# The diagonal of the recurrence's scores as feature sums by a matrix of ones

## The edit

VectorE multiplies keys by queries element by element (into `aT`), ScalarE rounds the product to float32r (`diag_high`, in the space of `st`), and VectorE subtracts to get the rest (`diag_low`, in the space of `aT`). TensorE multiplies a 128x128 matrix of ones by the high and the low part, 512 columns at a time, so every row of PSUM holds the sums over features. VectorE takes the diagonal out as before. The `scaled` step that level 0 waits for now comes from the subtraction. A few semaphores are merged (`lb_step`), without effect on the order.

```diff
+            ones = keep("ones", [P, P], F32R, c, "right")
...
                         if L == 0:
                             pe.wait_ge(ro_ready, j + 1)
-                            for c in range(TT):
-                                mm = pe.matmul(ps[:, c * P:(c + 1) * P], hK[:, c * P:(c + 1) * P],
-                                               fQ[:, c * P:(c + 1) * P], start=True, stop=True)
+                            for h in range(2):
+                                at = slice(h * HALF, (h + 1) * HALF)
+                                pe.matmul(bank(h), ones[:, :], diag_high[:, at], start=True, stop=False)
+                                mm = pe.matmul(bank(h), ones[:, :], diag_low[:, at], start=False, stop=True)
...
             def group(n0, advn, func, feature=False, head=None, first_head=False, square_at=()):
+                if head is not None:
+                    act.wait_ge(diag_made, head + 1)
+                    act.activation(diag_high[:, :], aT[:, :], ACT.Copy).then_inc(diag_hi, 1)
                 for o in range(7):
                     evac(n0, advn, o, func)
...
                 link(dve.tensor_scalar(k[:, :, 0, :], f[:, :, 0, :], -1.0, 1.0, ALU.mult, ALU.add))
-                dve.tensor_scalar(k[:, :, 1, :], f[:, :, 1, ::-1], -1.0, 1.0, ALU.mult, ALU.add).then_inc(scaled, 1)
+                link(dve.tensor_scalar(k[:, :, 1, :], f[:, :, 1, ::-1], -1.0, 1.0, ALU.mult, ALU.add))
                 dve.wait_ge(read_done, j + 1)
+                q = fQ[:, :].rearrange("p (a par t) -> p a par t", par=2, t=P)
+                kq = aT[:, :].rearrange("p (a par t) -> p a par t", par=2, t=P)
+                link(dve.tensor_tensor(kq[:, :, 0, :], k[:, :, 0, :], q[:, :, 0, :], ALU.mult))
+                dve.tensor_tensor(kq[:, :, 1, :], k[:, :, 1, ::-1], q[:, :, 1, :], ALU.mult).then_inc(diag_made, 1)
                 link(dve.tensor_tensor(hQ[:, :], fQ[:, :], fF[:, :], ALU.mult))
+                dve.wait_ge(diag_hi, j + 1)
+                dve.tensor_tensor(diag_low[:, :], aT[:, :], diag_high[:, :].bitcast(F32), ALU.subtract).then_inc(scaled, 1)
                 pair_keys(1)
```

More of the change, by code:

```diff
@@ L319, in build @@
             mk = keep("mk", [P, (LEVELS - 1) * HALF], U8, c, "right")
+            ones = keep("ones", [P, P], F32R, c, "right")
             sso = keep("sso", [P, TT], where=c, side="right")
             rso = keep("rso", [P, TT], where=c, side="right")
+        with ExitStack() as c:
+            keep("clear_of_fF_to_tot", [P, 7 * T], where=c, side="right")
+            diag_low = keep("diag_low", [P, T], F32R, c, "right")
+            keep("clear_of_kS", [P, T], where=c, side="right")
+            diag_high = keep("diag_high", [P, T], F32R, c, "right")
         with ExitStack() as c:
@@ L430, in build @@
         proj_stored = [sem(f"proj_stored{s}") for s in range(2)]
-        lb_diff = sem("lb_diff")
-        lb_sig = sem("lb_sig")
-        lb_ready = sem("lb_ready")
+        lb_step = sem("lb_step")
         sig_ready = sem("sig_ready")
@@ L484, in build @@
         cat_loaded = sem("cat_loaded")
+        diag_made = sem("diag_made")
+        diag_hi = sem("diag_hi")
         pool_passed = sem("pool_passed")
@@ L974, in _ @@
             group(2, 0, False, nothing)
+            pe.wait_ge(mask_set, LEVELS)
             pe.nop().then_inc(k_turned, 1)
@@ L1483, in _ @@
             group(0, 0, ACT.Silu, True)
-            act.wait_ge(lb_diff, 1)
-            act.activation(lb[:, 0, :], lb[:, 2, :], ACT.Sigmoid).then_inc(lb_sig, 1)
-            act.wait_ge(lb_ready, 1)
+            act.wait_ge(lb_step, 1)
+            act.activation(lb[:, 0, :], lb[:, 2, :], ACT.Sigmoid).then_inc(lb_step, 1)
+            act.wait_ge(lb_step, 3)
             group(1, 0, ACT.Sigmoid, True)
@@ L1927, in _ @@
             dve.wait_ge(lb_loaded, 16)
-            dve.tensor_tensor(lb[:, 2, :], lbs[:, 0, :], lbs[:, 1, :], ALU.subtract).then_inc(lb_diff, 1)
+            dve.tensor_tensor(lb[:, 2, :], lbs[:, 0, :], lbs[:, 1, :], ALU.subtract).then_inc(lb_step, 1)
             dve.wait_ge(setup_moved, 16)
@@ L1934, in _ @@
                    .then_inc(mask_set, 1)
+            dve.tensor_scalar(ones[:, :], ident[:, :], 0.0, 1.0, ALU.mult, ALU.add).then_inc(mask_set, 1)
             dve.wait_ge(rel_loaded, 16)
@@ L1946, in _ @@
                 split(P_MIX + 4 + q)
-            dve.wait_ge(lb_sig, 1)
-            dve.tensor_scalar(lb[:, 1, :], lb[:, 0, :], -1.0, 1.0, ALU.mult, ALU.add).then_inc(lb_ready, 1)
+            dve.wait_ge(lb_step, 2)
+            dve.tensor_scalar(lb[:, 1, :], lb[:, 0, :], -1.0, 1.0, ALU.mult, ALU.add).then_inc(lb_step, 1)
             for n in (1, 2):
@@ L2058, in read_out @@
                    .then_inc(ro_ready, 1)
-            per_head = 5 + 5 * 7 + 2 * 6
+            per_head = 7 + 5 * 7 + 2 * 6
             dve.wait_ge(ext_stored, 16)
```

## The program it belongs to

```python
f = lb + (1.0 - lb) * jax.nn.sigmoid(hf)      # forget gate
rq = jax.nn.silu(hq); rk = 1.0 - f; rv = hi
...
b = jnp.cumsum(gi, axis=2)                    # gi = log f
diff = b[:, :, :, None, :] - b[:, :, None, :, :]
decay = jnp.exp(jnp.where(causal, diff, -jnp.inf))
scores = jnp.einsum('bhtk,bhsk,bhtsk->bhts', qi, ki, decay)
o = einsum('bhts,bhsv->bhtv', scores, vi) + einsum('bhtk,bhkv->bhtv', qi * exp(b), state)
```

## The kernel as it stood

| what | value |
|---|---|
| time, median of 3 runs | 1889.31 us (1888.82 to 1889.9) |
| profiled execution: time, span | 1889.1 us, 1887.5 us |
| TensorE (PE) busy | 1869.3 us (99%) |
| VectorE (DVE) busy | 1126.6 us (60%) |
| ScalarE (ACT) busy | 676.1 us (36%) |
| GpSimd (POOL) busy | 406.1 us (22%) |
| granted TensorE clock | 1.0 of full speed |

### One profiled run, no edit

How to read it: one execution, slowest core, us unless ns; L and a number is a source line. 1 busy time by engine, 2 the same in 40 slices (tenths; PEclk the granted TensorE clock), 3 DMA queues, 4 the chain that set the end, 5 groups by cost and what they waited for, 6 DMA issues and landing times. The chain is left out here.

```text
span 1887.5 us, 24459 instructions
## 1 busy us (share of the span) xinstructions
PE 1869.3 (99%) x9171; PEld 1545.9 (82%) x9171; DVE 1126.6 (60%) x1591; ACT 676.1 (36%) x1029; POOL 406.1 (22%) x319
## 2 busy tenths in 40 slices
PE   9999999999999999999999999999999999999999
PEld 8888888888888888888888667888888888888887
DVE  6966666665556641156667773377666656655464
ACT  7423323233334533210223663353323333333332
POOL 2043422341103110002222310000434222411030
PEclk9999999999999999999999999999999999999999
DMA  5355444437866433324343410133554454368653
GB/s 182 112 201 184 145 169 161 161 129 253 312 198 191 133 129 122 138 90 139 133 139 111 150 60 1 68 112 112 195 184 151 155 174 148 142 238 309 219 193 139
DMA packets 221341, 296.52 MB, mean 157 GB/s; under 512 B 15377, under 2 KB 117913, under 8 KB 221234
## 3 DMA queue, kind: packets, MB, share of 16 engines
q1 hardware_dynamic: 206752, 262.19, 40.8%
q0 software_dynamic: 6272, 18.14, 2.9%
q10 hardware_dynamic: 8210, 14.75, 2.0%
HBM read 206.13 MB, written 92.56 MB: 158 GB/s over the span
## 5 line engine op out<-in xcount | busy, mean ns | idle before, releaser
L710 PE MATMUL ps<-hThi,whi 128*128 128x512 f32 x888 | 346.6, 390 | 0.2 <-DVE hid L1735 0.2
L712 PE MATMUL ps<-hThi,wlo 128*128 128x512 f32 x888 | 345.6, 389 | 0.0
L711 PE MATMUL ps<-hTlo,whi 128*128 128x512 f32 x888 | 345.6, 389 | 0.0
L710 PE MATMUL ps<-whi 128*128 128x512 f32 x616 | 240.0, 390 | 0.0
L712 PE MATMUL ps<-whi,wlo 128*128 128x512 f32 x616 | 239.7, 389 | 0.0
L711 PE MATMUL ps<-wlo,whi 128*128 128x512 f32 x616 | 239.7, 389 | 0.0
L710 PEld LDWEIGHTS ps<-hThi,whi 128*128 128x128 f32 x888 | 166.7, 188 | 35.1 <-issue 0.9
L712 PEld LDWEIGHTS ps<-hThi,wlo 128*128 128x128 f32 x888 | 166.7, 188 | 34.7
L711 PEld LDWEIGHTS ps<-hTlo,whi 128*128 128x128 f32 x888 | 166.7, 188 | 34.1
L710 PE MATMUL ps<-hXhi,whi 128*128 128x512 f32 x480 | 186.9, 389 | 0.7 <-issue 0.7
L712 PE MATMUL ps<-hXhi,wlo 128*128 128x512 f32 x480 | 186.8, 389 | 0.0
(11 more groups left out here) (218 smaller groups left out, 2827.9 us busy)
## 6 DMA issues: line engine op xcount, KB each, us to landing
hid_scratch<-hid SPq DMA_DIRECT2D x132, 256.0 KB, 3.3
raw<-ffn_w_gate SPq DMA_DIRECT2D x44, 512.0 KB, 3.7
raw<-ffn_w_up SPq DMA_DIRECT2D x44, 512.0 KB, 4.9
wdb<-ffn_w_down SPq DMA_DIRECT2D x44, 512.0 KB, 4.1
wd_scratch<-wdb SPq DMA_DIRECT2D x88, 256.0 KB, 4.3
raw<-hid_scratch SPq DMA_DIRECT2D x80, 256.0 KB, 2.7
rawx<-hid_scratch SPq DMA_DIRECT2D x74, 256.0 KB, 2.8
raw<-w_in SPq DMA_DIRECT2D x28, 512.0 KB, 5.0
```

What stands on the lines that cost most here:

```text
L710: pe.matmul(dst, ahi, bhi, start=first, stop=False, skip_group_check=onto)
L711: pe.matmul(dst, ahi, blo, start=False, stop=False, skip_group_check=onto)
L712: return pe.matmul(dst, alo, bhi, start=False, stop=last, skip_group_check=onto)
```

## Measured

The edit hardly moved the run time (+0.42%).

The changed kernel took 1897.65 us (median of 5 runs, 1895.48 to 1897.7) against 1889.31 us (5 runs, 1888.82 to 1889.95): ratio 1.0042, 95% interval 1.003 to 1.0053, so 8.3 us slower. The profiled execution is the quickest of the five (1895.48 us, span 1893.9 us, 6.4 us longer than before). It shows a granted TensorE clock of 1.0; the four slower runs show 0.997 to 0.999, and that difference is part of the story.

The account below looks back on a forecast made before the run. TensorE was taken as the limit where the change acts, running matmuls back to back. Three heads losing 1.8 us each, less 0.9 us gained in the first, made 4.5 us slower: 1893.8 us, range 1890.6 to 1896.8.

Parts of the forecast that it names:

- the first mechanism: At level 0, half products, rounding and subtraction must come first, about 5.1 us from line 1996's start, so TensorE would stall.
- The saving: TensorE's level 0 block, 1.70 us, becomes 0.92 us and the next matmul loses less: about 0.9 us a head.
- The stall: TensorE at level 0 in heads two to four: waits about 2.7 us, net 1.8 us lost in each.
- the forecast's sum of 4.5 us: Over the four heads: three lose 1.8 us each, the first gains 0.9 us, 4.5 us slower.
- The first head didn't stall, as said: First head: its keys begin 5.7 us ahead of level 0, so no stall and a gain of 0.9 us.
- Later levels keep their distance to TensorE: Levels behind level 0 in each head: claimed to keep their spacing to TensorE, with no cost added to the sum.

## Looking back

### Why the prediction was wrong

The forecast was 1893.8 us in a range of 1890.6 to 1896.8, slower; the kernel took 1897.65 us. The direction and the first mechanism were right, and two further costs were missing. Heads are numbered 1 to 4, and level 0 is the diagonal.

- **The main cause of the loss** is that level 0 now waits for a chain (two half products, ScalarE's rounding, a subtraction) that VectorE starts only after it has read out the previous head's result, on TensorE's path. TensorE stalls 2.3 to 2.4 us in each of three heads. Two runs show that this is it. With the same matmuls on a fixed operand and no chain (the result then lacks the diagonal) the kernel took 1886.59 us, 2.8 us under the kernel before. With the whole chain kept but its products made ahead of the read-out, TensorE didn't wait at level 0 at all, and the kernel took 1887.57 us, level with the kernel before (95% interval of the ratio 0.9983 to 1.0001).
- **The saving** was put at 0.9 us a head and measured 0.86: the block fell from 1.70 to 0.93 us, the next matmul's step from 0.32 to 0.23.
- **The stall** was put at 2.7 us, or 1.8 net of the saving. It measured 2.56 us from start to start, and heads 2 and 3 cost 1.7 us net in the kernel in which little else was left to lose (GpSimd's multiplies held back, TensorE kept busy during the stall). That kernel was 3.9 us slower than before, at 1893.11 us, so the forecast's sum of 4.5 us (three times 1.8 less 0.9) was about that of this kernel, not of the changed one, and in part by luck: its four heads lose 2.9 us, and the other 1.0 us lies outside them and wasn't explained. Head 4 cost only 0.3 us net, not 1.8, since the kernel before already waited 1.7 us there at the later levels, for a product of VectorE that stood beside GpSimd's multiplies; 0.6 us of such waits were left. The first head didn't stall, as said.
- **The step that failed** is "Later levels keep their distance to TensorE", which put the cost behind level 0 at nothing. It left GpSimd out. The chain moved VectorE's work some 2 us later, into GpSimd's two multiplies of the gate, of 2.4 us each. When VectorE's subtraction started first, the copies of the level 1 keys behind it took 5.0 instead of 0.6 us and TensorE waited 1.1 us more, in two heads. When GpSimd started first, by 0.11 us, the subtraction took 3.3 instead of 1.2 us and the stall was 4.5 us. With GpSimd's multiplies held back until these copies were made, the copies took 0.62 us again and the extra waits of these two heads went.
- **A second term that was left out** is TensorE's clock. The forecast priced a stall at its length. Behind it the granted clock fell in some heads to 0.50, 1.2 GHz, and the matmuls stepped 0.43 instead of 0.23 us for 3 to 4 us. With the multiplies held back the kernel was 6.9 us slower than before, at clocks of 0.997 to 0.998; with the stall filled as well, by transposes whose result is overwritten, it was 3.9 us slower, at 1.0. The two heads that were quicker by the filling, by 1.6 us each, are the two whose clock had fallen.

In the changed kernel's own profiled run, at a clock of 1.0, the span was 6.4 us longer than before. The four heads hold 5.8 us of it: some 2.9 are stalls less savings, by the kernel that has these almost alone (multiplies held back, stall filled), and the other 2.8 stand in heads 2 and 3, where the collision is. The rest stands behind the last matmul, in that other kernel too, and its cause is open. The 2.2 us from this run to the median lie in runs with a clock of 0.997 to 0.999 that left no trace, so how they divide between the clock and a longer stall isn't shown; a later run of the same kernel at 0.996, 1902.86 us, has both, the long stall and the lower clock behind it. The kernel varies from run to run (1895.5 to 1903.6 us over 11 runs), and what decides, within a few tenths of a microsecond, which engine starts first wasn't tried. Filling the stall while the collision was left in gave 1894.2 to 1898.7 us and told nothing apart.

### What to carry to other kernels

When work moves from the engine that sets the time to another, lay the new chain out from its first possible start to the moment the limiting engine arrives; a stall of 2.6 us a head outweighed a saving of 0.86 here, and the same work started before the read-out caused no wait at that point. Ask too which third engine the shifted instructions will now meet: a shift of 2 us made a copy of 0.6 us take 5. And price a stall of a busy TensorE above its length, since the clock may fall behind it: here that cost 1.6 us for a stall of 2.4, in two heads of three.

### What the runs showed of the hardware

- A stall of 2.3 to 2.4 us between dense matmuls was followed by a lower granted clock (0.50, 1.2 GHz, at its lowest) in two of three heads of one profiled run and in none of another. In a third run all three stalls, of 4.5, 4.5 and 2.3 us, were followed by it. Transposes of the identity in place of the idling kept it at 1.0, or 0.999 in one run of eleven.
- GpSimd's multiplies and some of VectorE's instructions with all operands in on-chip memory outside PSUM shut each other out: a subtraction of 1.23 us took 3.31, two copies of together 0.62 us took 5.01, and a multiply of 2.4 us took 3.16 when it came second. VectorE's product of the identity with scores in PSUM took 0.69 us beside such a multiply, as without it (second and first head of the kernel before). Both orders occurred in one and the same kernel, and its time spread over 8 us.
